# A two-layer streaming encoder on eight cores: a sequence split of 2304 positions for each core, with no padded halo

### What is the reference?

```python
# layer A, groups of 128 positions
u, v, z = split(rms_norm(x) @ w_in, 3)
y = gelu(u) * (W_s @ layer_norm(gelu(v)) + b_s) * silu(z)
x = x + y @ w_out
# layer B
k, v = split(rms_norm(x, g_kv) @ w_kv, 2)      # left-padded by 8 chunks
q, z = split(rms_norm(x, g_b) @ w_qz, 2)
sc = q @ k.T * 64**-0.5 + rel_bias             # 16 heads of 64, band of 9 chunks
sc = where(valid, sc, NEG_INF)                 # valid: key position >= 0
x = x + ((softmax(sc) @ v) * silu(z)) @ w_out
out = rms_norm(x, g_f)
```

### Which lines change?

The two cores of a sequence now take 2304 positions each: the first positions 0 to 2303, the second positions 1792 to 4095, of which the first 512 give no output. So there are nine tiles, and both cores run stage A, keys and values, attention and output on all nine. Key blocks before tile 0 are left out of the steps: tile 0 has 2 blocks for each head pair, tile 1 has 4, the others 6. The halo flag and its multiplication go. Inside an attention tile the schedule is scaled to the number of steps, inserted work stands ahead of the score matmul of the same step (before, behind it), and the two parts of the softmax ending change places.

```diff
-OWN = 2048
+SPLIT = 2304
 HALO = 512
-NT = OWN + HALO
+NT = SPLIT
-NHALO_TT = HALO // TT
+NHALO_TT = 0
...
             def B_attn(ti):
-                steps = [(p, i) for p in range(8) for i in (2, 3, 4, 1, 0, 5)]
+                order = [i for i in (2, 3, 4, 1, 0, 5) if ti - 2 + i // 2 >= 0]
+                steps = [(p, i) for p in range(8) for i in order]
...
-                    if is_halo:
-                        cx.op(DVE, lambda: nc.vector.scalar_tensor_tensor(
-                            out=pv, in0=ev, scalar=hfl_t[:, 0:1], in1=mv_, op0=ALU.mult, op1=ALU.mult),
-                            reads=[E_b[e], b_hfl, b_M[2 * p], b_M[2 * p + 1]], writes=[P_b[e]])
-                    else:
-                        cx.op(DVE, lambda: nc.vector.tensor_tensor(out=pv, in0=ev, in1=mv_, op=ALU.mult),
-                              reads=[E_b[e], b_M[2 * p], b_M[2 * p + 1]], writes=[P_b[e]])
+                    cx.op(DVE, lambda: nc.vector.tensor_tensor(out=pv, in0=ev, in1=mv_, op=ALU.mult),
+                          reads=[E_b[e], b_M[2 * p], b_M[2 * p + 1]], writes=[P_b[e]])
...
+                def at(s_, fn_):
+                    sched.setdefault((s_ * nst) // 48, []).append(fn_)
+                for pp_, s_ in ((1, 2), (2, 8), (3, 13)):
+                    at(s_, lambda pp_=pp_: B_QZc(ti, pp_))
...
+                    at(15, lambda: B_front(ti + 1))
+                    for j_, s_ in enumerate((17, 20, 23, 26)):
+                        at(s_, lambda j_=j_: B_K(ti + 1, j_))
+                    for j_, s_ in enumerate((29, 32, 35, 38)):
+                        at(s_, lambda j_=j_: B_V(ti + 1, j_ // 2, j_ % 2))
                 pend = [emit_S(*steps[j]) for j in range(LOOK)]
...
                 for s, (p, i) in enumerate(steps):
+                    for fn_ in sched.pop(s, ()):
+                        fn_()
                     if s + LOOK < len(steps):
                         pend.append(emit_S(*steps[s + LOOK]))
-                    for fn_ in sched.get(s, ()):
-                        fn_()
-                    while fin1_q and fin1_q[0][0] <= s:
-                        _, pp_ = fin1_q.pop(0)
-                        fin2_q.append((s + 2, emit_fin1(*pp_)))
                     while fin2_q and fin2_q[0][0] <= s:
                         _, a_ = fin2_q.pop(0)
                         emit_fin2(*a_)
+                    while fin1_q and fin1_q[0][0] <= s:
+                        if fin2_q:
+                            _, a_ = fin2_q.pop(0)
+                            emit_fin2(*a_)
+                        _, pp_ = fin1_q.pop(0)
+                        fin2_q.append((s + 2, emit_fin1(*pp_)))
...
             B_load(0)
             B_load(1)
             B_front(0, pool_sq=False)
+            B_setup_M(0, 2)
             B_KV(0)
-            B_setup_M(0, 4)
-            B_front(1, pool_sq=False)
-            B_load(2)
-            B_setup_M(4, 8)
-            B_KV(1)
-            B_setup_M(8, 12)
-            B_front(2)
-            B_load(3)
-            B_setup_M(12, 16)
-            B_KV(2)
-            B_QZc(2, 0)
-            for ti in range(NHALO_TT, NTT):
+            B_setup_M(2, 8)
+            B_QZc(0, 0)
+            B_setup_M(8, 16)
+            for ti in range(NTT):
                 B_attn(ti)
                 B_out(ti)
```

More of the change, by code:

```diff
@@ L181, in build_program @@
     maskT_d = din("maskT", [128, NDQ])
-    hflag_d = din("hflag", [128, 1])
     w_ob_d = din("w_ob", [D, D])
@@ L189, in build_program @@
     else:
-        out_d = nc.dram_tensor("out_t", [D, OWN], F32, kind="ExternalOutput").ap()
+        out_d = nc.dram_tensor("out_t", [D, NT], F32, kind="ExternalOutput").ap()
         x1s = nc.dram_tensor("x1_scratch", [D, NT], F32, kind="Internal").ap()
@@ L534, in build_program @@
             gf_t = sb("gf_t", [128, 8], F32)
-            hfl_t = sb("hfl_t", [128, 1], F32)
             b_M = [Buf(f"M{h}") for h in range(16)]
-            b_mask, b_gkv, b_gb, b_gf, b_hfl = Buf("mask"), Buf("gkv"), Buf("gb"), Buf("gf"), Buf("hfl")
+            b_mask, b_gkv, b_gb, b_gf = Buf("mask"), Buf("gkv"), Buf("gb"), Buf("gf")
             tl_smallB = cx.new_tl("tl_smallB")
@@ L557, in build_program @@
             cx.dma(SP, gf_t[:], g_f[:, :], tl_smallB, writes=[b_gf])
-            cx.dma(SP, hfl_t[:], hflag_d[:, :], tl_smallB, writes=[b_hfl])
             cx.dma(SP, mask_t[:], maskT_d[:, :], tl_smallB, writes=[b_mask])
-            cx.seal(tl_smallB, [b_gkv, b_gb, b_gf, b_hfl, b_mask])
+            cx.seal(tl_smallB, [b_gkv, b_gb, b_gf, b_mask])
             def B_setup_M(h0, h1):
@@ L729, in geom @@
                     tsrc = ti - 2 + i // 2
-                    return q0, q1, dq0, tsrc % 4, i % 2, tsrc < NHALO_TT
+                    return q0, q1, dq0, tsrc % 4, i % 2, False
                 def emit_S(p, i):
@@ L789, in emit_fin2 @@
                     cx.unpin(bi)
+                fin1_q, fin2_q = [], []
                 LOOK = 3
-                pend = [emit_S(*steps[j]) for j in range(LOOK)]
[L793 to L805, removed]
+                sched = {}
+                nst = len(steps)
+                def at(s_, fn_):
+                    sched.setdefault((s_ * nst) // 48, []).append(fn_)
@@ new lines, in B_attn @@
+                for pp_, s_ in ((1, 2), (2, 8), (3, 13)):
+                    f_ = steps.index((2 * pp_, order[0]))
+                    assert (s_ * nst) // 48 <= max(0, f_ - LOOK - 1), (ti, pp_)
+                    at(s_, lambda pp_=pp_: B_QZc(ti, pp_))
+                if ti - 1 >= 0:
+                    at(1, lambda: B_final1(ti - 1))
+                    at(4, lambda: B_final2(ti - 1))
+                    if ti + 1 < NTT:
+                        at(4, lambda: B_load(ti + 1))
+                if ti + 1 < NTT:
+                    at(15, lambda: B_front(ti + 1))
[3 more added lines that the diff above has]
+                        at(s_, lambda j_=j_: B_V(ti + 1, j_ // 2, j_ % 2))
@@ L816, in B_attn @@
                         emit_fin2(*a_)
-                    first = (i == 2)
+                    while fin1_q and fin1_q[0][0] <= s:
[4 more added lines that the diff above has]
+                        fin2_q.append((s + 2, emit_fin1(*pp_)))
+                    first = (i == order[0])
                     if first:
@@ L822, in B_attn @@
                         fin1_q.append((s + 2, (p, state["obank"])))
-                for _, pp_ in fin1_q:
-                    fin2_q.append((0, emit_fin1(*pp_)))
+                for s_ in sorted(sched):
+                    for fn_ in sched[s_]:
+                        fn_()
                 for _, a_ in fin2_q:
                     emit_fin2(*a_)
+                for _, pp_ in fin1_q:
+                    emit_fin2(*emit_fin1(*pp_))
             def B_out(ti):
@@ L856, in B_final2 @@
                         reads=[xT_b[k], b_gf, rstd_b], writes=[xT_b[k]])
-                o0 = t0 - HALO
+                o0 = t0
                 cx.dma(SP, out_v[:, :, o0:o0 + TT], xT[:], tl_out[ti % 2], reads=xT_b)
@@ L922, in make_in_maps @@
         b, half = c // 2, c % 2
[L923 to L928, removed]
+        lo = 0 if half == 0 else SPLIT - HALO
         m = dict(shared)
-        m["x_t"] = xt
-        m["hflag"] = np.full((128, 1), float(half), dtype=np.float32)
+        m["x_t"] = np.ascontiguousarray(x[b, lo:lo + NT, :].T)
         in_maps.append(m)
@@ L947 @@
         b, half = c // 2, c % 2
-        out[b, half * OWN:(half + 1) * OWN, :] = res.results[c]["out_t"].T
+        o = res.results[c]["out_t"]
+        if half == 0:
+            out[b, 0:SPLIT, :] = o.T
+        else:
+            out[b, SPLIT:SEQ, :] = o[:, HALO:].T
     return out
```

### What did one profiled run look like?

The page is one execution under the profiler, slowest core; times in us unless marked ns, Lnnn a source line. Parts: engine busy times, 40 slices in busy tenths (PEclk is TensorE's granted clock), DMA queues, the critical chain, the costliest instruction groups (busy, mean ns, idle before and its releaser), DMA issues.

```text
span 1672.1 us, 28934 instructions; the slowest of 8 cores (1659.3 to 1672.1 us)
## 1 busy us (share of the span) xinstructions
PE 1222.9 (73%) x8736; PEld 889.1 (53%) x8736; DVE 865.3 (52%) x2160; ACT 594.3 (36%) x1241; POOL 178.3 (11%) x313
## 2 busy tenths in 40 slices
PE   4178888788888898788814487777776777686875
PEld 3047566566657576565712254555555555454543
DVE  1045556473646546473612457565656565655555
ACT  0033324141323324141302235454535454444453
POOL 3310101010110101010500200111111111111101
PEclk9999999898999999898967788888888888898987
DMA  9990110101010100100993300010101010101000
GB/s 173 181 150 2 51 44 9 51 1 51 2 51 2 51 31 22 51 1 26 125 169 94 108 17 1 1 51 1 52 2 52 1 51 1 51 1 51 1 26 26
DMA packets 54788, 76.66 MB, mean 46 GB/s; under 512 B 3057, under 2 KB 41969, under 8 KB 54385
## 3 DMA queue, kind: packets, MB, share of 16 engines
q0 software_dynamic: 11520, 27.27, 10.7%
q1 hardware_dynamic: 43122, 47.55, 9.2%
HBM read 83.20 MB, written 18.87 MB: 61 GB/s over the span
## 4 chain that ended last, share of the span: by engine, by line
PE 61%; DVE 14%; issue 9%; DMA 7%; ACT 7%; POOL 1%; DVEq 1%; ACTq 0%; SPq 0%; POOLq 0%
PE bank L475 10%; PE bank L390 9%; PE bank L445 5%; PE bank L442 5%; PE bank L644 5%; PE bank L837 4%; PE bank L685 4%; PE bank L659 4%; PE bank L705 3%; DVE th L462 2%; PE bank L736 2%; DVE th L459 2%; DVE xk L624 2%; PE bank L763 2%; DMA xT<-x_t 2%
## 5 line engine op out<-in xcount | busy, mean ns | idle before, releaser
L475 PE MATMUL bank<-yT,w_oa_sb 128*128 128x256 bf16 x1280 | 161.3, 294 | 55.2 <-DVE yT L464 55.2
L742 ACT ACTIVATE Eb<-bank 128x512 bf16<-128x512 f32 (+1 forms) x384 | 180.2, 523 | 39.4 <-PE bank L736 25.9
L475 PEld LDWEIGHTS bank<-yT,w_oa_sb 128*128 128x128 bf16 x1280 | 134.3, 105 | 82.2 <-issue 57.7
L763 PE MATMUL bank<-Pb,Vr 128*128 128x256 bf16 (+1 forms) x384 | 101.4, 265 | 89.5 <-DVE Pb L752 53.6
L442 PE MATMUL bank<-hT,w_in_sb 128*128 128x256 bf16 x1280 | 166.7, 273 | 0.0
L445 PE MATMUL bank<-hT,w_in_sb 128*128 128x256 bf16 x1280 | 166.7, 273 | 0.0
L390 PE MATMUL bank<-w_in_sb,hT 128*128 128x512 bf16 x640 | 158.3, 410 | 6.0 <-DVE hT L377 6.0
L752 DVE TENSOR_TENSOR Pb<-Eb,Mt 128x512 bf16<-128x512 bf16 x336 | 117.6, 379 | 80.7 <-ACT Eb L742 38.2
L395 ACT ACTIVATE gv<-bank 128x512 f32<-128x512 f32 x80 | 47.7, 597 | 313.5 <-PE bank L390 313.4
L237 POOL TENSOR_TENSOR sqb<-xTb 128x256 bf16<-128x256 f32 x128 | 78.7, 633 | 746.1 <-DVE xTb L841 448.4
L442 PEld LDWEIGHTS bank<-hT,w_in_sb 128*128 128x128 bf16 x1280 | 125.2, 98 | 19.0
(11 more groups left out here) (80 smaller groups left out, 1761.6 us busy)
## 6 DMA issues: line engine op xcount, KB each, us to landing
w_in_sb<-w_in POOLq DMA_DIRECT2D x24, 512.0 KB, 44.7
xT<-x_t SPq DMA_DIRECT2D x10, 1024.0 KB, 7.1
x_scratch<-xT SPq DMA_DIRECT2D x10, 1024.0 KB, 4.6
xTb<-x_scratch SPq DMA_DIRECT2D x10, 1024.0 KB, 5.5
out_t<-xTb SPq DMA_DIRECT2D x8, 1024.0 KB, 4.5
Mst<-biasT SPq DMA_DIRECT2D x16, 320.0 KB, 4.3
w_oa_sb<-w_oa POOLq DMA_DIRECT2D x16, 256.0 KB, 59.3
w_in_sb<-w_kv POOLq DMA_DIRECT2D x16, 256.0 KB, 16.2
```

The source lines that it names most:

```text
L475: ins = nc.tensor.matmul(bank[:, 0:TT], w_oa[:, kf, db * 128:(db + 1) * 128], yT[:, kf, :], start=(kf == 0), stop=(kf == 15))
L742: cx.op(ACT, lambda: nc.scalar.activation(out=Eb[e][:, 0:2 * n], in_=bank[:, 0:2 * n], func=AF.Exp), reads=[bb], writes=[E_b[e]])
L763: nc.tensor.matmul(bank[:, q0:q1], Vr[:, ks, half, p, 0:128], Pb[e][:, 0:n], start=first, stop=False)
```

### What were the times without the change?

| | before |
|---|---|
| median of the runs | 1673.27 us |
| profiled execution, own time | 1673.63 us |
| its span (core 1, the slowest) | 1672.1 us |
| spans of the eight cores | 1659.3 to 1672.1 us |
| mean granted TensorE clock of core 1 | 0.883 |
| TensorE matmul busy | 1222.9 us (73%), 8736 instructions |
| VectorE busy | 865.3 us (52%) |
| ScalarE busy | 594.3 us (36%) |
| GpSimd busy | 178.3 us (11%) |
| chain that ended last: TensorE, VectorE, issue, DMA | 61%, 14%, 9%, 7% |

### What was expected?

TensorE was taken to hold both stages, except in stage B's opening. Stage A tile 75 plus opening 26 minus added work 51 gave 50 us saved, from 1673 to 1623 us, range 1600 to 1646.

### Faster or slower?

The kernel now needs 2.4% less time.

| | after |
|---|---|
| median of the runs | 1632.43 us (before, in the same runs: 1674.55 us) |
| ratio to before | 0.9756, 95% interval 0.974 to 0.9773 |
| profiled execution, own time | 1636.07 us |
| its span (core 3, the slowest) | 1634.6 us |
| spans of the eight cores | 1623.2 to 1634.6 us |

The kernel became 2.4% faster, about 41 us. The profiled execution of the kernel after is one of its longer ones, so the two profiles differ by a little less, 37.5 us.

What follows compares the result with a forecast made beforehand.

Steps and rivals of the forecast that it cites:

- One stage A tile is 75.3 us, all of it on the path: Stage A: removing one of ten tiles saves 75.3 us, priced from the nine after the weight-bound first one (677.9 us).
- The opening gives back 26 us of 139: Start of stage B: two of three K/V blocks go, 16 bias-table preparations stay; attention starts near 958 us, about 26 saved.
- seven pairs of tables at 7 us: Opening: after the first pair, seven further head pairs of bias tables take about 7 us each, 49 us.
- the 5.01 of the row used: Opening: a head pair's table fetch takes 5.01 us, plus 1.56 us of VectorE work, with ScalarE's exponential between.
- the 65 carried over: Opening: norm and K/V, which ended V at 909.9 us after the last stage A tile at 845, cover the first pair.
- One more attention tile and a K/V block cost 51 us: Attention stretch: added projections, output and a moved K/V block cost 51 us net; attention steps stay 384.
- the 54 us that the forecast added up before it took off 3: Added work: Q 10.5 and its gate half, 21 us; output 12.6, K 13.4, V 6.9; halo multiplication and filled gaps return 3.
- the sentence on the other side: Opening saves nothing (fetches behind weight traffic); inserts before score matmuls starve each tile about 1 us: some 1655 us; within 2%: 0.17.

### Why was the prediction right, and where its terms were off?

The kernel went from 1674.55 to 1632.43 us; the forecast was 1623, range 1600 to 1646. The main cause of the fall is one stage A tile less: with only that done to the kernel before, it took 1590.68 us beside 1670.80, and the end of stage A moved from 845.0 to 766.4 us with the rest nearly unchanged in length. The change as made ends stage A 75.7 us earlier. About half of that is gone at the end: behind stage A the attention stretch grew by 72.7 us, and the opening in front of it (from the last stage A tile to the first attention multiplication) shrank by 34.4.

*"One stage A tile is 75.3 us, all of it on the path": right.* The period of nine tiles, 677.9 us over nine, was the right price. TensorE was busy in 569 of those 678 us, and no transfer replaced the tile as the limit.

*"The opening gives back 26 us of 139": right in mechanism, too small.* It gave 34.4 (139.40 to 104.95 us). The forecast was that the 16 tables, not keys and values, would set the first attention multiplication. With fetch and exponential of 14 tables left out, the opening fell from 104.95 to 81.80 us, and from a mean of 100.5 to one of 79.9 over the eight cores, so they do. The mis-sized term is the round trips: seven pairs of tables at 7 us from the end of keys and values, 49 us. Measured from that end (841.1 us) to the first attention multiplication (874.25) were 33 us. One pair fewer was left, since the second pair had been fetched while keys and values were computed, and a pair took 5.2 us: the two staging buffers' round trips overlap, and the fetches took 2.9 to 3.6 us instead of the 5.01 of the row used. Against that, keys and values ended 72 us after stage A instead of the 65 carried over: the store of the last stage A tile took 27.22 us while the weights were loaded (25.16 before), and the load of the first tile 13.77 (10.76).

*"One more attention tile and a K/V block cost 51 us": too small.* The attention stretch grew by 72.7 us. The mis-sized term is TensorE's waits. Of the 54 us that the forecast added up before it took off 3, about 46 were TensorE's own work and 8 its waits. Measured, its busy time in this stretch grew by 40.4 us (505.69 to 546.10) and its idle time by 32.2 (182.0 to 214.2). Two things are in it.

First, the order of the inserted work, which the sum left out and only the sentence on the other side named, at about a microsecond for each tile. With the score matmul put ahead of the inserted work again, the kernel after took 1619.69 us, 0.9675 of before against 0.9756: about 13 us. With only the inserted work put first, the kernel before took 1691.22 us, 1.28% more. The order costs 1.5 us for each full tile of the kernel after (533.67 us for six, 524.53 with the score matmul first) and 3.3 us in the last tile, and 2.2 us for each tile of the kernel before (705.10 us for its attention stretch, against 687.70). With the inserted work first, the score matmul's exponential and table multiplication stand behind the ScalarE and VectorE work of the inserted projection, and behind the 3.25 us of the final norm; TensorE's wait for the table multiplication in five tiles is 65.0 us, against 32.7 in the same kernel with the score matmul first. Not all of this is added idle time: other waits shrink in return, and in five tiles the undone order gave 1.8 us less idle and 6.1 us less busy time at a slightly higher clock. That the order is the cause is shown by undoing it and by doing it alone; how its cost divides between waiting and clock was not isolated.

Second, the two short tiles at the start (two and four key blocks for each head pair, where the others have six) cost more than their matmuls. They took 128.89 us, with TensorE busy for 87.78, where the kernel before ran its first attention tile in 73.25: 55.6 us more, above the 51 forecast for the whole stretch, and the order has no part in it (130.99 us with the score matmul first). Tile 1 has a third fewer steps than a full tile, yet took 80.9 us: the norm of the next tile comes earlier in a squeezed schedule, while its input can be loaded only when the output store has freed the buffer (4.65 us for the store, 5.13 for the load behind it), so TensorE waited 8.8 us for the squares. With that work four steps later the wait was 3.8 us and the tile 77.4; the kernel, 1629.31 us, was not told apart from the change as made. Tile 0, with two steps for each head pair, waits 7.57 us at its end for the last softmax endings (3.36 in a full tile); no run took that wait away, so its share is only read from the trace.

With the score matmul first again, the attention stretch was still 62 us longer than before (750.00 us): 57.7 more in the short tiles, 5.3 more in the six full tiles, and 0.7 less in the last. What makes these 5 us stays open.

So the frame of the forecast held (a stage A tile lies on the path with its whole period, and the tables set the end of the opening), but part of the total's agreement is luck: the opening gave 8 us more than forecast, and the attention stretch cost 22 us more. With the second error alone the time would have been some 1645 us, at the edge of the range.

### What carries over to other kernels?

Price a removed tile by its period in the steady stage, and look at each stretch behind it by itself: here 41 of 76 us were left. When one diff rebalances work and also reorders its schedule, cost the two apart; a step that moves no work can move the time by 1%, because a long insert ahead of a short producer puts that producer's consumers behind the insert's own work on ScalarE and VectorE. Tiles with less work than the schedule was cut for keep their fixed latencies (store, load, norm), so scaling positions with the number of steps is not enough.

### What did the runs show of the hardware?

In this trace a wait of a few microseconds costs TensorE once more behind it. The windows view of the kernel after, around the first key projection inserted in tile 7, before which TensorE had waited 5.13 us:

```profile
1501.42:1504.99 3.57, 3.57 (x17) 2.46 (x18) 3.47 (x11) 0.00 (x0) 0.00 (x0) 0.50 0.00 0
1507.00:1508.80 1.80, 1.80 (x19) 1.62 (x17) 0.50 (x2) 1.19 (x4) 0.00 (x0) 1.00 0.01 5
```

```profile
1501.42 3.57 PE L641 MATMUL bank<-xk,w_in_sb 128*128 128x256 bf16 x16 [5.13 <-DVE xb L627]
...
1506.75 1.91 PE L641 MATMUL bank<-xk,w_in_sb 128*128 128x256 bf16 x16
```

Behind that wait the granted clock is 0.50, the lower level of 1.2 GHz, and the 16 matmuls of the key projection take 3.57 us. Two microseconds later it is 1.00, the higher level of 2.4 GHz, and the next 16 take 1.91. The two waits for the table multiplication earlier in the same tile, 1.97 and 2.55 us, were followed by the lower level too (0.54 from 1474.20 to 1475.20 us, 0.50 from 1478.30 to 1481.00). The Trainium skill, page "TensorE: Matmul & The Clock Gate", section "Part 1: The HAM clock gate (the "warmup" mystery)", says that the clock rests at half rate and that activity releases it; this trace agrees with that pair of rows.

Two other figures of these traces can be of use. The nine stores of 1 MB from stage A in the kernel after take 4.7 us from issue to landing (median); the last one, issued while the weights of stage B were loaded, took 27.22. No run left those loads away, so that they are the cause is not shown. And the multiplication of a 128x512 bf16 tile of attention weights by its table took VectorE 0.747 us with the halo flag as a further factor, in the kernel before, and 0.423 us without it.
